# A two-layer decoder step on one core: combine and second norm by tile, x's tiles as they land, four weight units split by two other engines

## The chip, the core and the metric

The kernel runs on one core of one Trainium2 chip. The core has five engines, each with its own instruction stream: TensorE (PE) multiplies matrices into PSUM, VectorE (DVE) and ScalarE (ACT) work elementwise, GpSimd (POOL) does so too and issues the indirect transfers, and SyncE (SP) issues transfers only. They meet through semaphores. Transfers go over the queues of SP, ACT and POOL. The metric is the device time of one execution in microseconds.

## The reference

One step of a decoder trunk: 512 prompt tokens and 8 sample tokens (520 rows of 1024 columns), two layers, float32.

```python
for l in range(DEPTH):
    proj = jnp.einsum('btd,de->bte', x, w_in[l])          # 1024 -> 3584 columns, ten parts
    xa, ga, qb, fb, vb, gb, qc, kc, vc, gc = jnp.split(proj, pts, axis=-1)
    ya, h_new, conv_new = _rglru_mixer(xa, ga, ...)       # convolution of 4 taps, gates, a linear recurrence
    yb, sb_new = _hgrn2_mixer(qb, fb, vb, gb, ...)
    yc, sc_new = _retention_mixer(qc, kc, vc, gc, ...)
    y_mix = jnp.einsum('bte,ed->btd', jnp.concatenate([ya, yb, yc], axis=-1), w_out[l])
    x = _layernorm(ALPHA * x + y_mix, ln1_g[l], ln1_b[l])
    x = _layernorm(ALPHA * x + _moe(x, ...), ln2_g[l], ln2_b[l])   # 16 experts, 2 per token
```

## The kernel before, in words

x lies in SBUF as five tiles: four of 128 prompt rows (tiles 0 to 3) and one of the 8 sample rows (tile 4). A layer runs in stages. TensorE transposes x tile by tile into PSUM, ScalarE copies each to `xsT` (the high half) and VectorE subtracts to get the low half; products are made of three matmuls of halves. Then come 14 parts of the input projection and four of the output projection, each of two weight units (28 and 8 units of 128x1024). The mixers' elementwise work lies between them on VectorE, ScalarE and POOL. After the first norm the router sorts tokens, POOL scatters rows to DRAM (`xd`), and 8 pairs of experts run over 24 weight units each. Their outputs go to `yd` in DRAM, POOL fetches two rows per token back, and the rows are added to x and normed.

A weight unit is loaded by SP into one of six `raw` slots and split into a high and a low half in one of four `ws` slots, for which TensorE's `m_used` must have freed the slot. For the projections POOL does both halves (`mixer_parts`, L468 and L470); for the experts ScalarE makes the high half (L1212) and VectorE the low half (L1842).

What sets the order is each engine's program, written out by hand, with one hardware loop over the layers (`Fori(0, DEPTH)`) on each engine and counters that depend on the loop's register. Around the change:

- At the start ACT issues `ident`, x and all tables; VectorE waits for x (L1341) and reports all its tiles, then waits for the tables, casts `lev` (L1345) and goes into the layer. SP writes a block of zeros to `yd`, loads units 0 and 1, waits for the tables, loads four more units and then the small parameters (37 loads, L378 to L396). VectorE makes a few constants from them (L1373 to L1407), and only then does ScalarE empty the first projected part `xa` (L960).
- TensorE's PSUM has two halves that alternate by `turn()`; a half is given back by the engine that reads it. In the transposes that is VectorE after the low half (L1365).
- After the experts, in the tail: ScalarE scales the first fetched row of each token (L1289), VectorE adds both (L1902, L1904) for all five tiles, then all statistics (`column_stats`, L1678), one `bn_aggr` per tile, one square root for all tiles on ScalarE (L1293), one reciprocal, then ScalarE scales tile by tile in `NORM_ORDER` (L1297) and VectorE multiplies and adds gain and bias (L1707, L1709); tile 3 is done by POOL (L492, L494), ahead of its first weight units of the next layer.

```python
for t in range(TILES):                                   # VectorE, in the pass over the experts
    dve.wait_ge(s["got_scaled"], (before + rnd) * TILES + t + 1)
    STT(x[0:r, t, :], x[0:r, t, :], keep_x[0:r, 0:1], landed[2 * t][0:r, :], ALU.mult, ALU.add)
    STT(x[0:r, t, :], landed[2 * t + 1][0:r, :], weight[0:r, t, 1:2], x[0:r, t, :], ALU.mult, ALU.add)
...
for i in range(2):                                       # VectorE, after the passes
    column_stats(i, 2)
norm_stats(2, 2)
for t in VECTOR_TILES:
    gain(t, lngb2)
```

## Time and profile before

| what | value |
|---|---|
| median of 3 runs | 1720.19 us (1717.39 to 1724.79) |
| the profiled execution's own time | 1724.69 us |
| its span | 1722.9 us |
| busy PE, DVE, ACT, POOL | 1328.8, 1034.9, 734.2, 357.6 us (77%, 60%, 43%, 21%) |
| chain of waits, by engine | PE 45%, DVE 22%, issue 12%, ACT 8% |
| moved from and to HBM | 278.45 MB read, 50.70 MB written |

In the rows below a line number is that of the kernel before. A timeline row gives when an instruction, or several alike, began, how long they were busy, the engine, the line, what was written from what, how many they are, and in brackets how long the engine had stood idle and what released it. "issue" means that nothing in the profile held the engine. SPq, ACTq and POOLq are the sequencers of these engines, on which transfers are issued; the time of such a row is that of issuing. Only one pass over the experts runs in each layer.

### The profile page before, as it was taken

Reading aid. Unit: us, or ns where it says so; the run is one execution under the profiler, and the core shown is the slowest. Engines: PE = TensorE matmul, PEld = TensorE weight load, DVE = VectorE, ACT = ScalarE, POOL = GpSimd, SP = SyncE. Lnnn points to the kernel's source line nnn. Section 1 sums busy time; section 2 is a strip of 40 time slices with the busy share of each in tenths; the row PEclk is TensorE's granted clock in tenths of the full one; section 3 lists DMA queues with packets and bytes.
Section 4 is the critical chain, followed back from the end, with each engine's and each line's share of the span. In section 5 each row is a group of like instructions: output and inputs, shape, how many; then the busy total and the mean of one; then the engine's idle time right before and its main releaser. Section 6 shows DMA issues by size and latency. Waiting matters only on the chain.

```text
span 1722.9 us, 24082 instructions
## 1 busy us (share of the span) xinstructions
PE 1328.8 (77%) x8114; PEld 1160.7 (67%) x8115; DVE 1034.9 (60%) x1245; ACT 734.2 (43%) x787; POOL 357.6 (21%) x207
## 2 busy tenths in 40 slices
PE   4886998979509999999049589898784399999970
PEld 4876878869407777777049588787782287777750
DVE  2368251552437888887563962616425388888857
ACT  1132120210218888887213322121102388888852
POOL 3440162502120000000255312435111200000012
PEclk9995887979859999999569868788896599999995
DMA  6640131314058999998426301312230699999942
GB/s 188 215 152 16 50 112 40 110 36 140 1 221 304 390 376 393 401 390 294 115 79 191 111 26 40 98 57 94 64 111 0 243 365 395 394 389 390 401 171 107
DMA packets 179896, 330.30 MB, mean 192 GB/s; under 512 B 44632, under 2 KB 115968, under 8 KB 179680
## 3 DMA queue, kind: packets, MB, share of 16 engines
q1 hardware_dynamic: 134960, 256.76, 41.1%
q10 hardware_dynamic: 39984, 55.36, 9.2%
q0 software_dynamic: 4864, 17.04, 2.6%
q8 instruction: 50, 0.82, 0.2%
q14 instruction: 38, 0.31, 0.1%
HBM read 278.45 MB, written 50.70 MB: 191 GB/s over the span
## 4 chain that ended last, share of the span: by engine, by line
PE 45%; DVE 22%; issue 12%; ACT 8%; DVEq 4%; DMA 4%; ACTq 2%; SPq 1%; POOL 1%; POOLq 0%
PE ps L571 12%; PE ps L879 8%; PE ps L774 6%; DVE ws L1842 4%; PE ps L856 4%; PE ps L579 3%; ACT ws L1212 2%; DVE x L1709 2%; DVE ws_more L1842 2%; PE ps L628 1%; PE ps L720 1%; DVE x L1707 1%; DMA xd<-x,di 1%; PE ps L838 1%; PE ps L747 1%
## 5 line engine op out<-in xcount | busy, mean ns | idle before, releaser
L571 PE MATMUL ps<-xsT,ws 128*128 128x260 f32 x2112 | 273.7, 294 | 12.8 <-ACTq L963 6.9
L571 PEld LDWEIGHTS ps<-xsT,ws 128*128 128x128 f32 x2112 | 270.9, 201 | 14.8 <-issue 13.1
L856 PE MATMUL ps<-ws,XeT 128*128 128x512 f32 x1152 | 276.6, 396 | 1.1 <-DVE XeT L1848 1.1
L856 PEld LDWEIGHTS ps<-ws,XeT 128*128 128x128 f32 x1152 | 215.7, 190 | 47.5 <-issue 1.9
L470 POOL TENSOR_TENSOR ws<-raw,ws 128x1024 fp32r<-128x1024 f32 x72 | 184.3, 2560 | 10.6 <-issue 0.5
L1842 DVE TENSOR_TENSOR ws<-raw,ws 128x1024 fp32r<-128x1024 f32 x128 | 152.0, 1222 | 19.0 <-ACT ws L1212 18.6
L468 POOL TENSOR_SCALAR ws<-raw 128x1024 fp32r<-128x1024 f32 x72 | 88.0, 1222 | 343.0 <-PE ps L571 177.8
L521 POOL DMA_INDIRECT raw_a<-yd,do x6 | 5.8, 962 | 642.0 <-DMA yd<-yb 640.8
L1212 ACT ACTIVATE ws<-raw 128x1024 fp32r<-128x1024 f32 x128 | 129.0, 1055 | 19.2 <-PE ps L879 15.6
L774 PE MATMUL ps<-ws,xsT 128*128 128x256 f32 (+1 forms) x960 | 119.7, 289 | 11.0 <-DVE xsT L1672 11.0
L774 PEld LDWEIGHTS ps<-ws,xsT 128*128 128x128 f32 (+1 forms) x960 | 113.3, 177 | 17.0 <-DVE xsT L1672 11.5
L1842 DVE TENSOR_TENSOR ws<-raw_a,ws 128x1024 fp32r<-128x1024 f32 x96 | 112.0, 1219 | 3.5 <-ACT ws L1212 3.2
L1212 ACT ACTIVATE ws<-raw_a 128x1024 fp32r<-128x1024 f32 x96 | 98.6, 1057 | 13.6 <-PE ps L856 13.6
L879 PE MATMUL ps<-ws,hT 128*128 128x512 f32 x384 | 95.9, 399 | 0.0
L579 PE MATMUL ps<-ws,xsT 128*128 128x256 f32 (+1 forms) x720 | 90.9, 290 | 5.5 <-DVEq L1593 3.8
L879 PE MATMUL ps<-ws_more,hT 128*128 128x512 f32 x384 | 94.9, 396 | 0.0
L856 PE MATMUL ps<-ws_more,XeT 128*128 128x512 f32 x384 | 94.6, 395 | 0.0
L579 PEld LDWEIGHTS ps<-ws,xsT 128*128 128x128 f32 (+1 forms) x720 | 85.4, 177 | 11.1 <-issue 4.6
L1848 DVE TENSOR_TENSOR XeT<-ps,XeT 128x1024 fp32r<-128x1024 f32 x32 | 39.1, 1222 | 80.9 <-ACT XeT L1225 80.9
L838 PE MATMUL ps<-tab,Xe 128*128 128x128 f32 x256 | 37.0, 293 | 65.4 <-DMA Xe<-xd 65.3
L555 PE MATMUL ps<-tab,x 128*128 128x128 f32 (+1 forms) x80 | 16.1, 377 | 88.9 <-DVEq L1710 49.6
L879 PEld LDWEIGHTS ps<-ws_more,hT 128*128 128x128 f32 x384 | 72.2, 188 | 17.1
(345 smaller groups left out, 2077.9 us busy)
## 6 DMA issues: line engine op xcount, KB each, us to landing
raw<-in_exp_w_up SPq DMA_DIRECT2D x96, 512.0 KB, 8.3
raw<-in_exp_w_gate SPq DMA_DIRECT2D x64, 512.0 KB, 8.1
raw<-in_w_in SPq DMA_DIRECT2D x56, 512.0 KB, 4.0
raw_b<-in_exp_w_gate SPq DMA_DIRECT2D x48, 512.0 KB, 8.6
raw_a<-in_exp_w_down SPq DMA_DIRECT2D x48, 512.0 KB, 4.8
raw_b<-in_exp_w_down SPq DMA_DIRECT2D x48, 512.0 KB, 7.4
xd<-blank SPq DMA_DIRECT2D x32, 512.0 KB, 4.9
raw_a<-in_exp_w_up SPq DMA_DIRECT2D x32, 512.0 KB, 8.2
```

Source lines behind the costliest of these rows:

```text
L468: nc.gpsimd.tensor_scalar(dst[0], raw[:, slot, :], 1.0, 0.0, ALU.mult, ALU.add)
L470: nc.gpsimd.tensor_tensor(dst[1], raw[:, slot, :], dst[0].bitcast(f32), ALU.subtract).then_inc(s["m_low"], 1)
L571: op = nc.tensor.matmul(ps[:, b + 2 * c + th, 0:HALF], w[a][:, k, c * P:(c + 1) * P], xsT[:, bb, 4 * half + k, th * HALF:(th + 1) * HALF], ...
L579: op = nc.tensor.matmul(ps[0:r, b + t % 4, 256 * (t // 4):256 * (t // 4) + 256], xsT[:, bb, 4 * half + k, t * P:t * P + r], w[a][:, k, :], ...
L774: op = nc.tensor.matmul(ps[0:r, b + t % 4, 256 * (t // 4):256 * (t // 4) + 256], ysT[:, bb, 4 * half + k, t * P:t * P + r], w[a][:, k, :], ...
L838: op = nc.tensor.transpose(ps[:, 2 * e + k // 4, (k % 4) * P:(k % 4) * P + SLOTS], rows[:, k, :], ident)
L856: op = nc.tensor.matmul(ps[:, 2 * e + m, :], XeT[:, bb, e, 2 * q + kk, :], w[a][:, kk, :], start=q + kk + i3 == 0, stop=q == 3 and kk == 1 ...
L879: op = nc.tensor.matmul(ps[:, 4 + 2 * e + half, :], hT[:, e, bb, q, :], expert_split(k0, a)[:, half * 512:half * 512 + 512], start=q + i3 ...
L1212: nc.scalar.activation(expert_split(k, 0), expert_raw(k), ACT.Copy).then_inc(s["w_high"], 1)
L1709: TT(x[0:r, t, :], x[0:r, t, :], gb[0:r, 1, :], ALU.add)
L1842: TT(expert_split(k, 1), expert_raw(k), expert_split(k, 0).bitcast(f32), ALU.subtract)\
L1848: TT(XeT[:, 1, e].rearrange("p k c -> p (k c)"), ps[:, 2 * e:2 * e + 2, :].rearrange("p b c -> p (b c)"), XeT[:, 0, e].rearrange("p k c -> ...
```

## The change

- The loop over the layers is written out on all five engines: counters become constants.
- At the start, ACT issues only `ident` and x, the sample tile first, and each prompt tile has a semaphore of its own. TensorE takes the tiles in the order 4, 0, 1, 2, 3 (`TAIL_ORDER`), each when it has landed. The tables go out on POOL's queue after x has landed; `lev` is loaded as bytes; `ident_bf` is gone.
- The first four weight units of a layer (`FIRST_UNITS`) are split by ScalarE (`first_highs`) and VectorE (`first_lows`): in layer 0 after x's transposes, in layer 1 ahead of the tail of layer 0. POOL begins with unit 4.
- SP issues the small parameters after unit 3 rather than after unit 5, as 25 loads rather than 37. The zero block for `yd` goes out ahead of unit 8, and the zero blocks for `xd` in layer 0 only.
- The tail goes tile by tile in `TAIL_ORDER`: add, statistics, aggregate, square root, reciprocal, and beside these the scaling and gain of the tile before. POOL's `gain` of tile 3 goes to VectorE.

The diff, cut to its core:

```diff
+FIRST_UNITS = SPLIT_SLOTS
+PARAMETERS = 2 + DEPTH + 2 * (2 + CONV_W - 1) + 2 * 2 * 2 + 2 + 1
+TAIL_ORDER = (4, 0, 1, 2, 3)
...
+        def unit_low(engine, l, k):
+            if k < FIRST_UNITS:
+                engine.wait_ge(s["first_low"], l * FIRST_UNITS + k + 1)
+            else:
+                engine.wait_ge(s["m_low"], l * (MIX_UNITS - FIRST_UNITS) + k - FIRST_UNITS + 1)
...
+                load(convb[:], A["conv_b"][l].rearrange("(c p) -> p c", p=P))
+                load(lam[:], A["rglru_lambda"][l].rearrange("(c p) -> p c", p=P))
+                for d in range(DEPTH):
+                    load(lbl[:, d, :], A["hgrn_lb_logits"][d].rearrange("(c p) -> p c", p=P))
...
+                    load(convw[:, c, :], A["conv_w"][l, :, cs].rearrange("j p -> p j"))
                     for jj in range(CONV_W - 1):
-                        sp.dma_start(csst[:, c, jj, :], A["state_conv"][l, :, jj, cs].rearrange("n p -> p n"),
-                                      allow_slow_non_contiguous=True).then_inc(s["params_loaded"], 16)
+                        load(csst[:, c, jj, :], A["state_conv"][l, :, jj, cs].rearrange("n p -> p n"))
+                    load(h0[:, c, :], A["state_rglru_h"][l, :, cs].rearrange("n p -> p n"))
...
+                    for hh in range(2):
+                        pr = slice(64 * hh, 64 * hh + 64)
+                        load(gw[pr, gate, :, pr], A[w][l, hh::2, :, :].rearrange("c i j -> i c j"))
+                        load(gbias[pr, gate, :], A[bb][l, hh::2, :].rearrange("c j -> j c"))
...
-                    if k == 2:
-                        sp.wait_ge(s["tables_loaded"], 64)
-                    if k == RAW_SLOTS:
+                    if k == FIRST_UNITS:
+                        if l == 0:
+                            sp.wait_ge(s["zeroed"], 1)
                         parameters(l)
...
+                    if l == 0 and k == 8:
+                        sp.dma_start(yd_v[N_EXPERTS].rearrange("s (c d) -> s c d", c=4),
+                                     blank[:].unsqueeze(1).to_broadcast([SLOTS, 4, 256])).then_inc(s["blanked"], 16)
                     for half in range(2):
                         load_mixer(l, pairs, k, w_in_v[l, :, 4 * half:4 * half + 4, c:c + 256])
-                        if 8 <= k < 8 + N_EXPERTS:
+                        if l == 0 and 8 <= k < 8 + N_EXPERTS:
...
-                if k < SPLIT_SLOTS:
-                    wait_apart(pool, s["e_used"], pairs * PAIR_UNITS + PAIR_UNITS - EXPERT_SPLIT_SLOTS + k + 1)
-                else:
-                    wait_apart(pool, s["m_used"], l * MIX_UNITS + k - SPLIT_SLOTS + 1)
+                wait_apart(pool, s["m_used"], l * MIX_UNITS + k - SPLIT_SLOTS + 1)
...
+            for t in range(4):
+                pool.wait_ge(x_loaded[t], 16)
+            pool.dma_start(tab[:, P:TABLE_W], A["tables"][:, P:TABLE_W]).then_inc(s["tables_loaded"], 16)
+            pool.dma_start(lev[:], A["levels"]).then_inc(s["tables_loaded"], 16)
+            pool.dma_start(rw[:], A["router_w"].rearrange("(k p) e -> p k e", p=P)).then_inc(s["tables_loaded"], 16)
+            pool.dma_start(rb[:], A["router_b"].rearrange("(e o) -> e o", o=1)).then_inc(s["tables_loaded"], 16)
...
+                def fetch(passes):
+                    wait_apart(pool, s["out_rows"], passes)
+                    for e in range(2):
+                        wait_apart(pool, ye_out[e], passes * (PAIRS * 16) + 16)
+                    for t in TAIL_ORDER:
+                        r = rows_of(t)
+                        for j in range(2):
...
-                gain(lngb2, "ln2_scaled", 64, "x_tile_ready_g")
+                        fetch(pool.snap(before + rnd))
+                fetch(pool.value_load(passes_i[0:1, l + 1:l + 2], min_val=1, max_val=DEPTH * PASSES))
...
-                for t in range(TILES):
+                for t in TAIL_ORDER:
                     r = rows_of(t)
                     b = turn()
-                    wait_apart(pe, *tile_done("x_tile_ready", l, t))
+                    if l:
+                        pe.wait_ge(s["x_tile_ready"], (l - 1) * TILES + TAIL_ORDER.index(t) + 1)
+                    elif t < 4:
+                        pe.wait_ge(x_loaded[t], 16)
+                    pe.sem_inc(s["waits_apart"], 1)
...
+            def first_highs(l, pairs):
+                for k in range(FIRST_UNITS):
+                    act.wait_ge(mixer_raw_loaded[k], l * (MIX_UNITS // RAW_SLOTS * 16) + 16)
+                    act.wait_ge(s["e_used"], pairs * PAIR_UNITS + (PAIR_UNITS - EXPERT_SPLIT_SLOTS + k + 1))
+                    nc.scalar.activation(mixer_split(k, 0), raw[:, k, :], ACT.Copy).then_inc(s["first_high"], 1)
...
+                def scale_first(t, passes):
+                    r = rows_of(t)
+                    act.wait_ge(got[t], passes * 32)
+                    nc.scalar.activation(landed[2 * t][0:r, :], landed[2 * t][0:r, :], ACT.Identity, scale=weight[0:r, t, 0:1])\
+                        .then_inc(s["got_scaled"], 1)
+                def scale_tile(t, i):
+                    r = rows_of(t)
+                    act.wait_ge(s["mv_ready"], l * (TILES + 1) + i + 2)
+                    nc.scalar.activation(lnrs[0:r, t, 0:1], mv[0:r, t, 1:2], ACT.Sqrt, bias=eps[0:r, 0:1]).then_inc(s["std_ready"], 1)
+                    act.wait_ge(s["lnrs_ready"], l * (TILES + 1) + i + 2)
+                    nc.scalar.activation(x[0:r, t, :], x[0:r, t, :], ACT.Identity, bias=lnrs[0:r, t, 1:2],
+                                         scale=lnrs[0:r, t, 0:1]).then_inc(s["ln2_scaled"], 1)
...
+                    first_highs(l + 1, act.snap(done * PAIRS))
+                for i, t in enumerate(TAIL_ORDER + (None,)):
+                    if t is not None:
+                        scale_first(t, done)
+                    if i > 0:
+                        scale_tile(TAIL_ORDER[i - 1], i - 1)
...
-            dve.wait_ge(s["x_loaded"], TILES * 16)
-            dve.sem_inc(s["x_tile_ready"], TILES - 1)
-            dve.sem_inc(s["x_tile_ready_g"], 1)
-            dve.wait_ge(s["ident_loaded"], 16)
-            dve.wait_ge(s["tables_loaded"], 64)
-            nc.vector.tensor_copy(lev[:], Z[:, 0:len(LEVELS) * P])
-            V.tensor_copy(before_bf[:], table("before"))
-            V.tensor_copy(ident_bf[:], ident)
-            dve.drain()
-            dve.sem_inc(s["tables_ready"], 1)
...
+            def first_lows(l):
+                for k in range(FIRST_UNITS):
+                    dve.wait_ge(s["first_high"], l * FIRST_UNITS + k + 1)
+                    TT(mixer_split(k, 1), raw[:, k, :], mixer_split(k, 0).bitcast(f32), ALU.subtract).then_inc(s["first_low"], 1)
...
+                def add_rows(t, i, passes):
+                    r = rows_of(t)
+                    dve.wait_ge(s["got_scaled"], passes * TILES + i + 1)
+                    STT(x[0:r, t, :], x[0:r, t, :], keep_x[0:r, 0:1], landed[2 * t][0:r, :], ALU.mult, ALU.add)
+                    dve.drain()
+                    STT(x[0:r, t, :], landed[2 * t + 1][0:r, :], weight[0:r, t, 1:2], x[0:r, t, :], ALU.mult, ALU.add)
...
+                    first_lows(l + 1)
+                dve.wait_ge(s["ln_loaded"], l * 64 + 64)
+                for i, t in enumerate(TAIL_ORDER + (None,)):
+                    if t is not None:
+                        r = rows_of(t)
+                        add_rows(t, i, done)
+                        for h in range(2):
+                            V.bn_stats(stats[0:r, t, 6 * h:6 * h + 6], x[0:r, t, h * 512:(h + 1) * 512])
                         dve.drain()
-                        dve.sem_inc(s["combined"], 1)
-                for i in range(2):
-                    column_stats(i, 2)
-                norm_stats(2, 2)
-                dve.wait_ge(s["ln_loaded"], l * 64 + 64)
-                for t in VECTOR_TILES:
-                    dve.wait_ge(s["ln2_scaled"], l * TILES + NORM_ORDER.index(t) + 1)
-                    gain(t, lngb2)
-                    dve.sem_inc(s["x_tile_ready"], 1)
+                        V.bn_aggr(mv[0:r, t, :], stats[0:r, t, 0:12])
+                        dve.drain()
+                        dve.sem_inc(s["mv_ready"], 1)
+                    if i > 0:
+                        u = TAIL_ORDER[i - 1]
+                        dve.wait_ge(s["ln2_scaled"], l * TILES + i)
+                        gain(u, lngb2)
+                        dve.sem_inc(s["x_tile_ready"], 1)
+                    if t is not None:
+                        dve.wait_ge(s["std_ready"], l * (TILES + 1) + i + 2)
+                        V.reciprocal(lnrs[0:r, t, 0:1], lnrs[0:r, t, 0:1])
+                        dve.drain()
+                        STT(lnrs[0:r, t, 1:2], mv[0:r, t, 0:1], -1.0, lnrs[0:r, t, 0:1], ALU.mult, ALU.mult)
+                        dve.drain()
+                        dve.sem_inc(s["lnrs_ready"], 1)
```

ScalarE's stream at the start, before; `tab` holds the tables with `ident` in its first columns, `rw` and `rb` are the router's, `mixer` takes `levels`:

```order
L913 DMA tab<-in_tables 128x128
L915 DMA x<-in_x_prompt 128x1024 x4
L916 DMA x<-in_x_sample 8x1024
L917 DMA tab<-in_tables 128x3136
L918 DMA mixer<-in_levels 128x768
L919 DMA rw<-in_router_w 128x8x16
L920 DMA rb<-in_router_b 16x1
```

And now, down to the first weight units' high halves (`ws<-raw`):

```order
L923 DMA tab<-in_tables 128x128
L924 DMA x<-in_x_sample 8x1024
L926 DMA x<-in_x_prompt 128x1024 x4
L942 TENSOR_LOAD passes_i [waits passes_known]
L942 ISA x2
L949 ACT_TABLE_LOAD
L949 ACTIVATE xsT<-ps 128x8x8 [waits xT_ps]
L949 ACTIVATE xsT<-ps 128x8x128 [waits xT_ps] x4
L933 ACTIVATE ws<-raw 128x1024 [waits e_used,mixer_raw_loaded0]
```

The tables have left this stream, the sample tile stands first, and the splits follow the five copies to `xsT`.

SP's stream in layer 0, from the last weight units ahead of the parameters, before:

```order
L352 ISA [waits v_split]
L352 DMA raw<-in_w_in 128x4x256
L378 ISA
L378 DMA convw<-in_conv_w 128x4x1
L380 ISA
L380 DMA convb<-in_conv_b 128x1
L381 DMA lam<-in_rglru_lambda 128x1
L383 DMA lbl<-in_hgrn_lb_logits 128x1 x2
```

And now, from unit 3 on:

```order
L363 DMA raw<-in_w_in 128x4x256 [waits v_split]
L383 DMA convb<-in_conv_b 128x2x1 [waits zeroed]
L383 DMA lam<-in_rglru_lambda 128x2x1
L383 DMA lbl<-in_hgrn_lb_logits 128x2x1 x2
L383 DMA convw<-in_conv_w 128x4x1
L383 DMA csst<-in_state_conv 128x8x1 x3
L383 DMA h<-in_state_rglru_h 128x8x1
```

The parameters now follow unit 3 and wait for `zeroed`; a load of `convb`, `lam` or `lbl` fetches both column blocks at once.

VectorE's stream in the tail, from the statistics on, before:

```order
L1678 BN_STATS stats<-x 128x6 x4
L1678 BN_STATS stats<-x 8x6
L1695 BN_AGGR mv<-stats 128x2 x4
L1695 BN_AGGR mv<-stats 8x2
L1699 RECIPROCAL lnrs<-lnrs 128x5 [waits std_ready]
L1701 SCALAR_TENSOR_TENSOR lnrs<-mv,lnrs 128x5
L1913 REGISTER_ALU
L1707 TENSOR_TENSOR x<-x,lngb 128x1024 [waits ln2_scaled,ln_loaded]
L1709 TENSOR_TENSOR x<-x,lngb 128x1024
```

And now, in the middle of the tail, from tile 0's additions to tile 1's (`lnrs` holds the norm's scale and shift, `lngb` its gain and bias, `raw_a` the fetched rows):

```order
L1868 SCALAR_TENSOR_TENSOR x<-x,keep_x,raw_a 128x1024 [waits got_scaled]
L1870 SCALAR_TENSOR_TENSOR x<-raw_a,weight,x 128x1024
L1955 BN_STATS stats<-x 128x6 x2
L1957 BN_AGGR mv<-stats 128x2
L1737 TENSOR_TENSOR x<-x,lngb 8x1024 [waits ln2_scaled]
L1739 TENSOR_TENSOR x<-x,lngb 8x1024
L1967 RECIPROCAL lnrs<-lnrs 128x1 [waits std_ready]
L1969 SCALAR_TENSOR_TENSOR lnrs<-mv,lnrs 128x1
L1867 REGISTER_ALU
```

The statistics stand between the additions of one tile and the gain of the tile before it, and each tile has a reciprocal of its own.

## Rows read from the trace of the kernel before

**Rows 1.** Page, part 5: line, engine, operation, shapes, count; busy us, mean ns; idle before.

```profile
L470 POOL TENSOR_TENSOR ws<-raw,ws 128x1024 fp32r<-128x1024 f32 x72 | 184.3, 2560 | 10.6 <-issue 0.5
...
L1842 DVE TENSOR_TENSOR ws<-raw,ws 128x1024 fp32r<-128x1024 f32 x128 | 152.0, 1222 | 19.0 <-ACT ws L1212 18.6
...
L468 POOL TENSOR_SCALAR ws<-raw 128x1024 fp32r<-128x1024 f32 x72 | 88.0, 1222 | 343.0 <-PE ps L571 177.8
...
L1212 ACT ACTIVATE ws<-raw 128x1024 fp32r<-128x1024 f32 x128 | 129.0, 1055 | 19.2 <-PE ps L879 15.6
```

**Rows 2.** Timeline of the start: start us, us, engine, line, operation, count [idle before, releaser].

```profile
11.14 3.65 PE L555 MATMUL ps<-tab,x 128*128 128x128 f32 x16 [11.14 <-DVEq L1341]
...
17.67 1.04 POOL L468 TENSOR_SCALAR ws<-raw 128x1024 fp32r<-128x1024 f32 x1 [16.12 <-DMA raw<-in_w_in]
...
19.46 2.15 DVE L1345 CAST lev<-mixer 128x768 uint8<-128x768 f32 x1 [17.15 <-DMA rb<-in_router_b]
...
24.10 1.22 DVE L1365 TENSOR_TENSOR xsT<-ps,xsT 128x1024 fp32r<-128x1024 f32 x1 [1.38 <-issue]
...
32.33 25.56 PE L571 MATMUL ps<-xsT,ws 128*128 128x260 f32 x192 [1.02 <-DVEq L1366]
...
50.67 0.16 DVE L1373 SCALAR_TENSOR_TENSOR lamt<-lam 128x2 f32<-128x2 f32 x1 [18.51 <-DMA flag<-in_layer_flag]
...
63.46 0.60 ACT L960 ACTIVATE mixer<-ps 128x520 f32<-128x520 f32 x1 [11.81 <-DVEq L1408]
...
64.77 24.75 PE L571 MATMUL ps<-xsT,ws 128*128 128x260 f32 x192 [6.88 <-ACTq L963]
```

**Rows 3.** Timeline, SyncE's loads (SPq) at the start and, last row, at the boundary.

```profile
4.03 17.79 SPq L352 DMA_DIRECT2D raw<-in_w_in  x6
...
22.00 0.38 SPq L378 DMA_DIRECT2D convw<-in_conv_w  x1
...
48.57 0.45 SPq L396 DMA_DIRECT2D flag<-in_layer_flag  x1
...
824.67 12.03 SPq L387 DMA_DIRECT2D csst<-in_state_conv  x3
```

**Rows 4.** Timeline of the boundary between the layers.

```profile
822.76 0.96 POOL L521 DMA_INDIRECT raw_a<-yd,do  x1 [0.30 <-issue]
...
829.22 1.15 ACT L1289 ACTIVATE raw_a<-raw_a,weight 128x1024 f32<-128x1024 f32 x1 [11.86 <-DMA raw_a<-yd,do]
...
830.40 1.28 DVE L1902 SCALAR_TENSOR_TENSOR x<-x,keep_x,raw_a 128x1024 f32<-128x1024 f32 x1 [20.32 <-ACT raw_a L1289]
...
839.67 1.15 ACT L1289 ACTIVATE Xe<-Xe,weight 128x1024 f32<-128x1024 f32 x1 [3.09 <-DMA Xe<-yd,do]
...
842.54 1.28 ACT L1293 ACT_TABLE_LOAD   x1 [0.69 <-issue]
...
849.63 6.01 DVE L1678 BATCH_NORM_STATS2 stats<-x 128x6 f32<-128x512 f32 x10 [3.20 <-issue]
...
859.73 3.32 DVE L1709 TENSOR_TENSOR x<-x,lngb 128x1024 f32<-128x1024 f32 x1
...
875.00 3.20 DVE L1709 TENSOR_TENSOR x<-x,lngb 8x1024 f32<-8x1024 f32 x1
...
883.09 1.22 DVE L1365 TENSOR_TENSOR xsT<-ps,xsT 128x1024 fp32r<-128x1024 f32 x1 [4.89 <-issue]
...
891.13 47.53 PE L571 MATMUL ps<-xsT,ws 128*128 128x260 f32 x384 [1.19 <-DVEq L1366]
```

**Rows 5.** Timeline of the end.

```profile
1678.35 1.15 ACT L1289 ACTIVATE raw_a<-raw_a,weight 128x1024 f32<-128x1024 f32 x1 [10.04 <-DMA raw_a<-yd,do]
...
1716.80 1.23 DVE L1709 TENSOR_TENSOR x<-x,lngb 128x1024 f32<-128x1024 f32 x1
...
1720.70 0.54 ACTq L1303 DMA_DIRECT2D out_y_sample<-x  x1
```

**Rows 6.** Chain of waits, in order of time: start us, us, what.

```profile
1668.34 2.63 DMA yd<-yb
```

More of the change, by code:

```diff
@@ L1302, in _ @@
-            act.wait_ge(*tile_done("x_tile_ready", DEPTH, TILES - 1))
-            act.dma_start(o_ys.rearrange("b o d -> (b o) d"), x[0:DEC_BATCH, 4, :]).then_inc(s["out_done"], 16)
+                        with act.If(most > rnd * SLOTS + SLOTS):
+                            again = act.snap(before + rnd + 1)
+                            for t in TAIL_ORDER:
+                                scale_first(t, again)
+                done = act.value_load(passes_i[0:1, l + 1:l + 2], min_val=1, max_val=DEPTH * PASSES)
```

207 lines of the change are left out of this document (88 added, 119 removed).

## The prediction

> **What bounds the kernel now.** I read the page first: TensorE is busy 77% of the span, so the time is TensorE's work plus the stretches in which it waits. The chain of waits then shows where these lie, and the timeline of each shows what ends them. Three of them are touched by the change.
>
> The start: TensorE makes its first transposes only at 11.1 us, when all of x has been reported to VectorE, and its first projection at 32.33 us [rows 2]. Between them stands VectorE, which at 19.46 is released by the last table (`rb`), casts `lev`, and only then lowers x's first tiles. After two parts of the projection TensorE stops again, from 57.9 to 64.77: ScalarE can't empty `xa` before 63.46, because the small parameters, whose last load (`flag`) SyncE issues at 48.57, reach VectorE at 50.67 [rows 2, 3].
>
> The boundary of the layers: the last expert output lands, POOL fetches rows, VectorE adds all five tiles, then all statistics, then all gains; its last gain ends at 878.2, and the next layer's projection starts at 891.13 [rows 4]. Until then TensorE has only x's transposes to do.
>
> The end: the same tail without a next layer, from 1678.35 to the last output at 1720.70 [rows 5].
>
> **The start, step by step.** *Removed:* the wait for all of x, for the tables, the `lev` cast; POOL's split of units 0 to 3. *Added:* four ScalarE copies and four VectorE subtractions. A copy of 128x1024 takes 1.06 us on ScalarE and a subtraction 1.22 on VectorE; the same pair took POOL 1.22 + 2.56 [rows 1]. x's last tile has landed at 11.1 [rows 2]; in the new order it shares the engines with four weight units and not with a blank write, so I keep 11.1. Then TensorE 1.83 (half of the 3.65 for two tiles [rows 2]), ScalarE 1.06, VectorE 1.22, and the first low half another 1.22: with 0.3 for handing over, the projection starts at 16.7. Unit 0 must be there by 14; before, it was there at 17.6 with the blank write ahead of it [rows 2], which as a bound makes the start 19.9. From 16.7 two parts take 25.56 [rows 2], to 42.3.
>
> The third part needs the parameters, so this wait decides. SyncE now issues 25 loads and not 37, after weight unit 3. The first unit goes out at 4.03 as before [rows 3], so the first parameter at about 5.9. Before, 36 steps took 48.57 - 22.00 = 26.6 us, 0.74 each [rows 3]. At that pace the last goes out at 24.4. But they now run beside x, weights and tables, and three such loads beside other traffic took 12.03, 4.0 each [rows 3]. If that traffic lasts to 20 us (before, the tables were in at 19.4 [rows 2]), four are out by then and the other 21 take 15.5, to 36. I take 30, between the two, landed at 32 (2.1 from issue to VectorE [rows 2, 3]). From there to ScalarE's read took 12.8 and to TensorE another 1.3 [rows 2]: 46.1. Part three starts at 46 where it started at 64.77: **18.8 us less**; with the ends of the parameters 12.6 (52.2) and 22.5 (42.3, no wait left).
>
> The tables now go out from POOL's queue once x is in, 1.6 MB at about 11.5. They are wanted by VectorE and ScalarE before the parameter sums, near 32; before, they took to 19.4 when issued beside x [rows 2], 15 us in all, and 11.5 + 15 = 26.5 is early enough. If that cover goes, each us past 32 is a us. POOL's own next work, unit 4, can't start before TensorE has used unit 0 (16.7 + 6.4), so nothing else is queued behind it. `lev` and `ident_bf` cost nothing: nobody waits for them any more. The 16 blank writes that layer 1 loses were beside weights that wait for TensorE: nothing.
>
> **The boundary.** POOL fetches in the same place, but tile 4 takes the first two issues. An issue and its gap take 0.96 + 0.30, so tile 0's second issue moves from 822.76 to 825.3, and ScalarE reads it 6.5 us later as before [rows 4]: 831.7, done 832.8. Then comes one table load, 1.28 [rows 4], and the first square root and its small steps, for which I allow 0.8: at 834.9 VectorE starts tile 0. One tile costs VectorE two additions (1.28 each [rows 4]), two statistics (6.01 / 10 each [rows 4]), two gains (1.23 each [rows 5]), and about 1.2 for the aggregate, the reciprocal, the drains and the hand-overs: 2.6 + 1.2 + 2.5 + 1.2 = 7.5. The fetches arrive 3.5 us apart (829.22 to 839.67 for three [rows 4]), so they are not late. ScalarE's scaling of one tile lies beside VectorE's addition of the next. Four tiles bring 864.9; the last tile's scaling is uncovered (1.2), its gain 2.6: 868.7, where before the end was 878.2. What is saved is the idle 3.2 ahead of the statistics and gains of 3.2 to 3.3 that stood beside POOL's gain and weight splits [rows 4] and now take 1.23; against it POOL's tile moves to VectorE, 2.6.
>
> Then VectorE enters the next layer. It idled 4.89 there after the loop's jump back and 1.38 at the program's start [rows 2, 4]; layers are now written out, so I take 1.4, to 870.1 (4.9 is the other end, 3.5 worse). Tiles 4 and 0 already wait in PSUM. Tile 1 and then tile 3 use the same half of PSUM, each needing TensorE 1.83, ScalarE 1.06, VectorE 1.22 and 0.4 of hand-over, 4.5; with 0.3 for tile 4 that is 9.3: projection at 879.4 and not 891.13, **11.7 us less**. The first four units are split while the rows are fetched: ScalarE stood idle for 11.86 ahead of the first scaling [rows 4], and 4 x 1.06 and a table load lie in that, so they cost nothing; if the weights came late, at most 4 us would show.
>
> **The end.** By the same steps VectorE ends 868.7 - 829.22 = 39.5 after the first scaling: 1678.35 + 39.5 = 1717.9. But the last output is now a full tile: 0.5 to issue and 2.6 to write (a 512 KB store took 2.63 [rows 6]) give 1721.0 against 1722.9: **1.9 us less**. If each tile showed a round trip to ScalarE it would be 6 us more than before, and 4 less if the small steps hide.
>
> Sum: 18.8 + 11.7 + 1.9 = 32.4. The profiled execution took 1724.69 (span 1722.9), so its own time would be 1692.3; the runs' median is 1720.19, 4.5 lower, hence **1688**. Constants in place of loop registers I count as zero.
>
> **A rule that speaks against it.** The csst loads needed 4.0 us each while POOL's row fetch was running, and 0.74 was the mean at the start [rows 3]. The Trainium skill, "DMA: Bandwidth & Descriptors", section "Queues, rings and completion order", says that each DMA engine goes round-robin over the queues that have work, one packet of a queue at a time. The trace agrees: a queue of four-byte pieces crawls beside queues of 4 KB rows. By that rule the parameters, moved to the front beside x and the tables, would be the thing that comes late.
>
> **Rivals.** (1) *Parameters starve.* For: 12.03 us for three of them [rows 3]. Against: x and the four units are only as much data as before the tables landed at 19.4. At 1.7 us each the last goes out at 48, part three starts where it did, and only 13.6 remain: 1707 (chance 0.12). At 4.0 each it goes out at 106, part three starts at about 122, 57 late, less 13.6: 1764, slower. It turns slower past 2.3 us each (0.03). (2) *The tail shows ScalarE.* If the square root and scaling of each tile (1.15 for the scaling, as in the fetch's row [rows 4], 2 us with the root and two hand-overs) don't lie beside VectorE's work, four tiles in two layers give back 16: 1704 (0.09). For it: a wait more per tile; against: the order puts 4 us of other work between. (3) *All covers hold.* No parameter wait and no first-tile wait: 1677 (0.08). (4) *The moves are absorbed:* the rest of layer 0 waits for something that doesn't shift (18.8 lost), and half of the boundary comes back (6): 1712 (0.04). Against it: from 90 us on the chain alternates between TensorE, VectorE and ScalarE, and no wait on a weight load stands in it.
>
> **How the numbers follow.** My forecast has 0.64, with a range of its own of 1679 to 1698 from the ends of the parameter wait. The range 1674 to 1706 takes in rivals 2 and 3 and half of rival 1; left out are the rest of it, the slower case and 4. About 0.5% is what a measurement of this kernel can tell from no change, 8.6 us. Faster than 1711.6: 0.64 + 0.12 + 0.09 + 0.08 = 0.93; within: 0.04; slower: 0.03.
>
> **What would show it.** First projection near 17 and third part near 46 in the timeline; VectorE's seven-step pattern of 7.5 us a tile with no wait on ScalarE inside; the next layer's projection some 48 us after ScalarE's first scaling of a full fetched tile, where it was 61.9 (891.13 - 829.22); the last chain step a full-tile output. Wrong would be: `flag` landing after 45, a VectorE wait of over 1 us in each tile, or a gap over 4 us before the next layer's first subtraction.

## The result and the profile after

The changed kernel took 1704.76 us (median of 4 runs, 1703.29 to 1705.9), the kernel before 1722.16 beside it (4 runs, 1717.39 to 1724.79): a ratio of 0.9909, 95% interval 0.9885 to 0.9933. Timed again later with other kernels it took 1701.59 against 1723.72, 0.9871 (0.9849 to 0.9893). So it is faster, by 17 to 22 us; the forecast was 1688, 32.4 less than before, and 1704.76 lies at the slow end of the range 1674 to 1706.

The span went from 1722.9 to 1704.0 us. Cut at four events of the timeline (TensorE's first gate matmul, the last expert store of each layer, the first projection of layer 1), it reads:

| stretch, us | before | after | after, second profile | forecast of the difference |
|---|---|---|---|---|
| start to the gates of layer 0 | 89.36 | 80.87 | 78.77 | -18.8 |
| gates to the last store of layer 0 | 728.04 | 728.90 | 728.61 | 0 |
| that store to layer 1's projection | 73.73 | 65.61 | 65.46 | -11.7 |
| projection to the last store of layer 1 | 777.21 | 774.51 | 773.66 | 0 |
| that store to the end | 54.56 | 54.11 | 54.60 | -1.9 |

Of the forecast's 32.4 us the first profile lacks 13.5: 10.3 at the start, 3.6 at the boundary and 1.4 at the end are missing, and the two layers' bodies give 1.8 that were not forecast.

The start in the timeline of the changed kernel (start us, us, engine, line, operation, count, in brackets the idle time before and what ended it), beside [rows 2, 3]:

```profile
12.43 9.44 SPq L383 DMA_DIRECT2D csst<-in_state_conv  x3
...
16.57 25.77 PE L582 MATMUL ps<-xsT,ws 128*128 128x260 f32 x192 [3.90 <-DVE ws L1376]
...
22.52 0.23 DVE L1400 CAST before_bf<-tab 128x128 bf16<-128x128 f32 x1 [2.69 <-DMA rb<-in_router_b]
...
23.27 3.23 SPq L383 DMA_DIRECT2D csst<-in_state_conv  x3
...
34.13 0.59 SPq L401 DMA_DIRECT2D flag<-in_layer_flag  x1
...
36.37 0.16 DVE L1403 SCALAR_TENSOR_TENSOR lamt<-lam 128x2 f32<-128x2 f32 x1 [13.62 <-DMA flag<-in_layer_flag]
...
38.74 1.04 POOL L473 TENSOR_SCALAR ws<-raw 128x1024 fp32r<-128x1024 f32 x1 [25.55 <-DMA raw<-in_w_in]
...
40.29 2.40 POOL L475 TENSOR_TENSOR ws<-raw,ws 128x1024 fp32r<-128x1024 f32 x1 [0.51 <-DMA raw<-in_w_in]
40.37 2.34 DVE L1426 TENSOR_TENSOR lamt<-lamt 128x2 f32<-128x2 f32 x1
...
55.02 0.60 ACT L974 ACTIVATE mixer<-ps 128x520 f32<-128x520 f32 x1 [17.68 <-DVEq L1438]
...
56.26 24.78 PE L582 MATMUL ps<-xsT,ws 128*128 128x260 f32 x192 [13.91 <-ACTq L977]
...
80.87 3.67 PE L609 MATMUL ps<-mixer,gw 128*128 128x260 f32 x16
```

TensorE's first projection starts at 16.57, as forecast (16.7), where it started at 32.33. The third part, forecast for 46, starts at 56.26, and the reader can see two delays. First, SyncE gets rid of three `csst` loads in 9.44 us, while the tables are under way (they are in at 22.52), and of the next three in 3.23; so `flag` goes out at 34.13 and not at 30 (at 32.01 in the second profile). Second, from `flag` at VectorE to ScalarE's copy it takes 55.02 - 36.37 = 18.65 us, not 12.8. VectorE's instructions in between work on 128x2 numbers and mostly take 0.16; but the one of 40.37 lasts until 42.71, and POOL's subtraction, started just before it, until 42.69. POOL splits units 4 to 7 back to back here, and each time one of VectorE's small instructions stands still until POOL's instruction is over: eight of them take 0.92 to 2.34 us, 11.3 more in all than at 0.16 each. The change itself puts these splits there: SyncE loads unit 4 only behind the parameters now, and POOL has waited 25.55 us for it when it begins at 38.74.

The boundary, beside [rows 4]; the store from which it is counted stood here in the kernel before:

```profile
817.40 0.35 ACTq L1249 DMA_DIRECT2D yd<-yb  x1
```

And in the changed kernel:

```profile
809.77 0.35 ACTq L1279 DMA_DIRECT2D yd<-yb  x1
...
815.98 4.63 DVE L1376 TENSOR_TENSOR ws<-raw,ws 128x1024 fp32r<-128x1024 f32 x4 [13.52 <-ACT ws L933]
816.06 1.98 POOL L523 DMA_INDIRECT raw_a<-yd,do  x1 [0.31 <-issue]
818.35 1.96 POOL L523 DMA_INDIRECT raw_a<-yd,do  x1 [0.30 <-issue]
...
827.31 1.15 ACT L1223 ACTIVATE raw_a<-raw_a,weight 128x1024 f32<-128x1024 f32 x1 [7.00 <-DMA raw_a<-yd,do]
...
830.68 1.28 DVE L1868 SCALAR_TENSOR_TENSOR x<-x,keep_x,raw_a 128x1024 f32<-128x1024 f32 x1 [0.20 <-issue]
...
838.29 1.28 DVE L1868 SCALAR_TENSOR_TENSOR x<-x,keep_x,raw_a 128x1024 f32<-128x1024 f32 x1 [0.19 <-issue]
...
866.02 0.22 DVE L1391 TENSOR_TENSOR xsT<-ps,xsT 128x64 fp32r<-128x64 f32 x1 [1.14 <-issue]
...
875.38 9.78 PE L582 MATMUL ps<-xsT,ws 128*128 128x260 f32 x66 [2.40 <-DVEq L1392]
```

From the store to the first scaling of a full tile it takes 827.31 - 809.77 = 17.5 us (11.8 before, forecast 14.3). Tile 0's two fetch issues, beside VectorE's four subtractions for the units, take 1.98 and 1.96 us and not 0.94. From then on things go as forecast: VectorE takes 838.29 - 830.68 = 7.6 us a tile (7.5), idles 1.14 at the layer's entry (1.4), and the projection starts 875.38 - 866.02 = 9.4 later (9.3).

The end, beside [rows 5, 6]: the same fetch without a next layer.

```profile
1649.89 0.35 ACTq L1279 DMA_DIRECT2D yd<-yb  x1
...
1657.10 0.96 POOL L523 DMA_INDIRECT raw_a<-yd,do  x1 [0.31 <-issue]
...
1662.24 1.15 ACT L1223 ACTIVATE raw_a<-raw_a,weight 128x1024 f32<-128x1024 f32 x1 [3.83 <-DMA raw_a<-yd,do]
...
1699.10 1.23 DVE L1739 TENSOR_TENSOR x<-x,lngb 128x1024 f32<-128x1024 f32 x1
```

Here tile 0's second issue takes 0.96, and the tile is scaled 12.35 us behind the store (10.0 before; with tile 4's two issues ahead of it, 12.5 by the forecast's terms).

### The profile page after: what moved, and what is told of

Its sections match the earlier page's. It is cut to its first block, busy times and chain, and to the rows that moved or that the text cites. A ratio compares the mean times of both kernels' runs of the same rounds, so it can differ in the third digit from the quotient of the medians.

```text
span 1704.0 us, 23141 instructions
## 1 busy us (share of the span) xinstructions
PE 1328.0 (78%) x8114; PEld 1158.6 (68%) x8114; DVE 1044.7 (61%) x1268; ACT 746.5 (44%) x804; POOL 323.9 (19%) x190
## 4 chain that ended last, share of the span: by engine, by line
PE 46%; DVE 22%; issue 12%; ACT 8%; DVEq 4%; DMA 3%; ACTq 2%; SPq 2%; POOL 1%; POOLq 0%
PE ps L582 12%; PE ps L889 8%; PE ps L784 6%; DVE ws L1881 4%; PE ps L866 4%; PE ps L590 3%; ACT ws L1242 2%; DVE ws_more L1881 2%; PE ps L638 2%; PE ps L730 2%; SPq L383 1%; DVE x L1739 1%; DVE x L1737 1%; DMA xd<-x,di 1%; PE ps L848 1%
## 5 line engine op out<-in xcount | busy, mean ns | idle before, releaser
L475 POOL TENSOR_TENSOR ws<-raw,ws 128x1024 fp32r<-128x1024 f32 x64 | 163.6, 2556 | 11.8 <-issue 2.9
L473 POOL TENSOR_SCALAR ws<-raw 128x1024 fp32r<-128x1024 f32 x64 | 81.6, 1275 | 371.9 <-issue 346.4
L1242 ACT ACTIVATE ws<-raw 128x1024 fp32r<-128x1024 f32 x128 | 129.0, 1055 | 19.2 <-PE ps L889 15.6
L784 PE MATMUL ps<-ws,xsT 128*128 128x256 f32 (+1 forms) x960 | 121.0, 290 | 10.6 <-DVE xsT L1702 10.6
L784 PEld LDWEIGHTS ps<-ws,xsT 128*128 128x128 f32 (+1 forms) x960 | 114.6, 178 | 16.8 <-issue 11.1
L523 POOL DMA_INDIRECT yb<-yd,do x4 | 3.5, 872 | 641.7 <-DMA yd<-yb 641.1
L590 PEld LDWEIGHTS ps<-ws,xsT 128*128 128x128 f32 (+1 forms) x720 | 81.6, 169 | 10.1 <-DVEq L1623 4.4
L866 PEld LDWEIGHTS ps<-ws_more,XeT 128*128 128x128 f32 x384 | 72.2, 188 | 16.9
```

Source lines behind the costliest of these rows:

```text
L473: nc.gpsimd.tensor_scalar(dst[0], raw[:, slot, :], 1.0, 0.0, ALU.mult, ALU.add)
L475: nc.gpsimd.tensor_tensor(dst[1], raw[:, slot, :], dst[0].bitcast(f32), ALU.subtract).then_inc(s["m_low"], 1)
L590: op = nc.tensor.matmul(ps[0:r, b + t % 4, 256 * (t // 4):256 * (t // 4) + 256], xsT[:, bb, 4 * half + k, t * P:t * P + r], w[a][:, k, :], ...
L784: op = nc.tensor.matmul(ps[0:r, b + t % 4, 256 * (t // 4):256 * (t // 4) + 256], ysT[:, bb, 4 * half + k, t * P:t * P + r], w[a][:, k, :], ...
L866: op = nc.tensor.matmul(ps[:, 2 * e + m, :], XeT[:, bb, e, 2 * q + kk, :], w[a][:, kk, :], start=q + kk + i3 == 0, stop=q == 3 and kk == 1 ...
L1242: nc.scalar.activation(expert_split(k, 0), expert_raw(k), ACT.Copy).then_inc(s["w_high"], 1)
```

## Experiments

Each edit is made in the changed kernel, except where said. Times are medians, ratios are against the kernel before. The interval of a single edit often overlaps the changed kernel's own; so the verdict on an edit rests on the stretch that it touches, read from its profile. Such a stretch varies without any edit of it: the gates start at 78.8 to 80.9 in the six profiles with the changed kernel's start, and the boundary takes 63.1 to 66.6 in the seven with its boundary. Differences are given to the changed kernel's first profile (80.87 and 65.6).

**The start: three single edits.**

```
+ if l == 0 and k == FIRST_UNITS:
+     pool.wait_ge(s["params_ready"], 1)     # in POOL's split of a unit
```

> One wait is added to the changed kernel: in layer 0 GpSimd splits no unit before the layer's small parameters are ready. Theory (GpSimd's splits hold VectorE's 128x2 instructions): from the flag at VectorE to ScalarE's copy takes about 7 us, as the same instructions take in layer 1 of the changed kernel (8.9 less a table load of 1.28 and one held instruction of 0.8), where it was 18.65; ScalarE copies at about 43.5; unit 4 is split at about 47 and TensorE starts its third part there, not at 56.26; 9 us faster, about 1696. Rival (the chain is long by itself, or the flag alone is late): ScalarE still copies at about 55, GpSimd starts after it, the third part moves to 58 or later; 2 us slower, about 1707.

```profile
34.65 0.16 DVE L1405 SCALAR_TENSOR_TENSOR lamt<-lam 128x2 f32<-128x2 f32 x1 [12.70 <-DMA flag<-in_layer_flag]
...
42.01 0.60 ACT L976 ACTIVATE mixer<-ps 128x520 f32<-128x520 f32 x1 [6.39 <-DVEq L1440]
...
46.27 25.86 PE L584 MATMUL ps<-xsT,ws 128*128 128x260 f32 x192 [3.83 <-POOL ws L477]
```

1692.07 us, 0.9841 (0.9813 to 0.987). The chain takes 42.01 - 34.65 = 7.4 us in place of 18.65 with the same instructions, so the 11.3 us of standing still are gone, although POOL starts unit 4 later (at 42.23). The third part starts at 46.27, the gates come 8.9 earlier. So POOL's splits made the chain long. The Trainium skill, "SBUF — State Buffer", section "Who interferes with whom", has the rule: VectorE and GpSimd share one pair of ports, which is an exclusive lock, and a VectorE instruction with two inputs in SBUF contends with a GpSimd instruction that reads SBUF. The trace agrees: the instruction of 40.37 has two inputs in SBUF, and its 0.16 us became 2.34, up to the end of POOL's instruction.

```
- for t in range(4): pool.wait_ge(x_loaded[t], 16)
+ pool.wait_ge(s["params_loaded"], PARAMETERS * 16)
  pool.dma_start(tab[:, P:TABLE_W], ...)     # and lev, rw, rb
# waits for the tables: VectorE's behind u_ready, ScalarE's before the gates
```

> The changed kernel with GpSimd's four loads of the tables issued only when all parameters have landed, and the waits for the tables moved behind the convolution on VectorE and before the gates on ScalarE. Theory (the 1.6 MB of tables compete with the 4-byte elements of csst): the first three csst issues take about 3 to 4 us as the second three do (3.23), not 9.44; the flag is issued at about 28, not 34.13; the chain behind it starts 6 us earlier, the third part at about 50; about 1699. Rival (SP's own queue holds them back: 512 KB weight pieces ahead, and 1024 elements each): the first three still take over 8 us, the flag is issued at 33 to 35, the third part stays at about 56, about 1705.

```profile
12.38 3.55 SPq L383 DMA_DIRECT2D csst<-in_state_conv  x3
...
27.91 0.59 SPq L401 DMA_DIRECT2D flag<-in_layer_flag  x1
...
38.66 0.61 ACT L972 ACTIVATE mixer<-ps 128x520 f32<-128x520 f32 x1 [7.59 <-DVEq L1435]
...
43.21 2.34 POOL L475 TENSOR_TENSOR ws<-raw,ws 128x1024 fp32r<-128x1024 f32 x1 [8.81 <-issue]
```

1694.6, 0.9855 (0.9826 to 0.9885). The first three `csst` go out in 3.55 us and `flag` at 27.91: it was the tables, not SyncE's own queue. The third part came even earlier than expected, at 45.70, for a reason I had not seen: POOL stood still for 8.81 us between the halves of unit 4 just behind its own table loads, so the chain (8.5 us) was hardly held. The gates start at 70.77.

```
- act.wait_ge(s["params_ready"], l + 1)      # ahead of the copies of xa
```

> The changed kernel without ScalarE's wait for the parameters ahead of its copies of the first part; it writes other columns than VectorE's parameter chain does. Theory (the third part waits for nothing but this chain): ScalarE copies at about 42.5, TensorE's third part starts at about 44 (unit 4 is split at 42.7 already), the chain on VectorE still ends at about 55 and the convolution at about 63, both under TensorE's two parts, and the gates start at about 68.5, not 80.87; 12 us faster, about 1693. Rival (something else holds TensorE, or the convolution then ends last): third part after 50, or gates no earlier than 78; no more than 3 us faster, about 1702 or more.

```profile
16.67 47.59 PE L582 MATMUL ps<-xsT,ws 128*128 128x260 f32 x384 [3.91 <-DVE ws L1375]
...
71.25 5.41 PE L609 MATMUL ps<-mixer,gw 128*128 128x260 f32 x16 [6.99 <-DVEq L1450]
```

1696.72, 0.9864 (0.9838 to 0.9891). All four parts (384 matmuls) run without a break from 16.67 to 64.3. Then TensorE waits 6.99 us for VectorE's convolution, because the parameter chain, still held, ends at about 59, and the convolution behind it takes 12.2 us beside POOL's splits, where it takes 6.7 in the changed kernel. So the wait moved to its real owner: gates at 71.25, not at 68.5.

Each of the three gives 9 to 10 us at the gates, and they are links of one path. All three together (here SyncE, not POOL, loads the tables, behind unit 5):

> The changed kernel with the three edits of the start alone: ScalarE's copies do not wait for the parameters, GpSimd splits nothing in layer 0 before they are ready, SP loads the tables behind unit 5. Theory (the start lost what the forecast had there): gates at about 65, 16 us before the changed kernel's 80.9, and all of it is still there at the end; 16 us under the changed kernel measured beside it. Rival (a later stretch of layer 0 gives part back, because GpSimd's units and the blanks come later): gates at 65, but from the gates to the last store over 732 us; 8 to 12 us under the changed kernel.

1686.02, 0.9775 (0.9756 to 0.9795), 15.6 under the changed kernel in the same group. The gates start at 65.05, 15.8 and 13.7 earlier than in the changed kernel's two profiles, and the rest of layer 0 takes 729.84: what the start gains is there at the end.

**The boundary.** In the kernel before, only the loops over the layers are written out:

```
- with dve.Fori(0, DEPTH) as l:              # on all five engines
+ for l in range(DEPTH):
- passes_i[0:1, bass.ds(l, 1)]
+ passes_i[0:1, l:l + 1]
```

> The kernel before with its loop over the layers written out on all engines, and nothing else. Theory (the layers written out give the shorter gap at the boundary and the 2.7 us of layer 1's body that were not forecast): VectorE's gap before layer 1's first instruction is about 1.1 us, not 4.89, the projection after it moves by the same, and layer 1 from its projection to its last store takes about 774.5, not 777.2; 5 to 6 us faster in all, about 1716. Rival (these come from the new tail and from the blanks that layer 1 no longer writes): the gap and layer 1's 777.2 stay, within 1 us of before, about 1721.

```profile
815.26 1.83 SPq L387 DMA_DIRECT2D csst<-in_state_conv  x3
...
817.89 0.35 ACTq L1249 DMA_DIRECT2D yd<-yb  x1
...
877.87 1.22 DVE L1365 TENSOR_TENSOR xsT<-ps,xsT 128x1024 fp32r<-128x1024 f32 x1 [0.80 <-issue]
...
885.82 4.40 PE L571 MATMUL ps<-xsT,ws 128*128 128x260 f32 x22 [1.29 <-DVEq L1366]
```

1712.23, 0.9947 (0.9927 to 0.9966). VectorE's gap at the layer's entry is 0.80 (4.89 before), and the boundary takes 885.82 - 817.89 = 67.9 us. Of the 8.1 us that the change gains there, 5.8 come with the loop written out alone, so, if the two add up, the new tail brings only 2.3 (1.4 to 4.8 over the seven profiles), where the forecast had 8.2 for it and 3.5 for the gap. The three `csst` loads, 12.03 us beside the fetch before [rows 3], take 1.83 ahead of it. What the run gained beyond the boundary (10.1 in all by the medians; 6.5 in layer 1's body in the profile, 770.7 in place of 777.2) is taken up below.

```
- if l + 1 < DEPTH: first_lows(l + 1)        # ahead of the first tile
+ if i == 0 and l + 1 < DEPTH:               # behind tile 4's statistics
+     first_lows(l + 1)
```

> The changed kernel with VectorE's four low parts of layer 1 moved from ahead of tile 4's rows to behind tile 4's statistics. Theory (VectorE's subtractions hold GpSimd's fetch issues): the two issues of tile 0 take about 0.95 us each, not 1.98 and 1.96, and tile 0's rows are scaled about 2 us earlier, 15.5 us behind the last store and not 17.5; the low parts, now in the hole, use up most of what that gives, so the time changes by 1 us at most, about 1704. Rival (the issues are long for another reason, or do not set the landing): tile 0 is scaled 17 us or more behind the store.

```profile
806.30 0.35 ACTq L1279 DMA_DIRECT2D yd<-yb  x1
...
812.69 0.97 POOL L523 DMA_INDIRECT raw_a<-yd,do  x1 [0.31 <-issue]
813.97 0.96 POOL L523 DMA_INDIRECT raw_a<-yd,do  x1 [0.30 <-issue]
...
819.18 1.15 ACT L1223 ACTIVATE raw_a<-raw_a,weight 128x1024 f32<-128x1024 f32 x1 [2.19 <-DMA raw_a<-yd,do]
```

1695.06, 0.9819 (0.9779 to 0.9859). The issues take 0.97 and 0.96, so the subtractions had held them. Tile 0 is scaled 12.9 us behind the store, more than the expected 2 earlier: units 6 to 9 are loaded into the raw buffers, six in all, that these subtractions free, so their loads moved away from the fetch as well. What is won is then spent on the subtractions, now in the gap in which VectorE waited for tile 0; the boundary takes 64.1, 1.5 less, which is within the spread without an edit. The kernel in which POOL's splits wait shows the same without an edit here: POOL comes to tile 0's first issue 0.1 us before VectorE's first subtraction, and not 0.1 us after it as in the changed kernel, the two issues take 0.97 and 0.96, tile 0 is scaled 15.0 us behind the store, and the boundary takes 63.1. Most of what the total is lower lies in the layers' bodies, which the edit does not touch (below); so it does in the next run, and nearly half of it in the one after.

```
+ if l and k == FIRST_UNITS:                 # in SP's loop over the units
+     sp.wait_ge(s["x_tile_ready"], (l - 1) * TILES + 2)
```

> The changed kernel with one more wait on SP: in layer 1 units 4 and on are loaded only when two of the five tiles are normalised. Theory (six weight units of 512 KB beside the fetch make tile 0's rows land late): from the start of the second issue of tile 0 to its landing takes about 6 us, as at the end of the kernel (5.1, where no weights are loaded), not 8.96; tile 0 is scaled about 15 us behind the last store, not 17.5, and the projection starts about 2.4 us earlier, 63.2 us behind the store, about 1702. Rival (the lateness is GpSimd's alone): landing stays at 8.5 to 9, boundary 65 to 66, about 1705.

```profile
804.85 0.35 ACTq L1281 DMA_DIRECT2D yd<-yb  x1
...
813.43 1.96 POOL L525 DMA_INDIRECT raw_a<-yd,do  x1 [0.30 <-issue]
...
819.19 1.15 ACT L1225 ACTIVATE raw_a<-raw_a,weight 128x1024 f32<-128x1024 f32 x1 [4.29 <-DMA raw_a<-yd,do]
```

1696.54, 0.984 (0.9802 to 0.9878). Here the issues are still long (1.96), but the rows land 819.19 - 813.43 = 5.8 us after the start of the second and not 9.0, and tile 0 is scaled after 14.3; the boundary takes 61.6, 4.1 less. The view of a stretch's transfers gives the median time from issue to landing, here of the first three fetches of full tiles. At the boundary of the changed kernel:

```profile
raw_a<-yd,do POOLq DMA_INDIRECT x3, 8.4
```

At the boundary of the kernel with SyncE's loads moved:

```profile
raw_a<-yd,do POOLq DMA_INDIRECT x3, 5.4
```

It is 5.1 at the changed kernel's end, where no weights are loaded, and 5.2 with the subtractions moved. So the late tile has two parts: about 2 us of issues held by VectorE (14.3 against the end's 12.35), and about 3 us of landing beside the weights (17.5 against 14.3).

```
- if i > 0: scale_tile(TAIL_ORDER[i - 1], i - 1)
+ if i == 0: scale_tile(t, 0)                # and VectorE's gain of tile 4
+ elif i > 1: scale_tile(TAIL_ORDER[i - 1], i - 1)
```

> The changed kernel with the 8-row tile normalised to its end (deviation, scaling, gain) before ScalarE turns to tile 0's rows. Theory (VectorE waits 5.25 us at the boundary because ScalarE holds tile 4's deviation back until tile 0's rows have come): VectorE starts tile 0 at about the same time, 20 us behind the store, but the 2.6 us of tile 4's gain no longer lie between tiles; the projection starts 3 to 4 us earlier, about 62 us behind the store; at the end the same gives under 1 us; about 1701. Rival (tile 0's landing sets all that follows, and the gain is hidden anyway): boundary 65 to 66, about 1705.

```profile
825.25 1.21 DVE L1741 TENSOR_TENSOR x<-x,lngb 8x1024 f32<-8x1024 f32 x1
...
826.66 1.28 DVE L1870 SCALAR_TENSOR_TENSOR x<-x,keep_x,raw_a 128x1024 f32<-128x1024 f32 x1 [0.20 <-issue]
```

1698.56, 0.9862 (0.983 to 0.9893). Tile 4's gain now lies ahead of tile 0's first addition. The boundary takes 62.3 as expected, 3.3 less, the end 53.75, 0.4 less.

**All together.** The three edits of the start, SyncE's later loads and tile 4 first:

> The changed kernel with five edits together: ScalarE's copies do not wait for the parameters; GpSimd splits nothing in layer 0 before they are ready; the tables are loaded by SP behind unit 5; SP's later loads in layer 1 wait for two tiles; the 8-row tile is normalised to its end first. If the three delays of the start add up (flag 6 us late, chain 11 us held, ScalarE's wait), the flag is issued at about 28, the chain ends at about 38, TensorE runs its four parts from 16.7 to about 64.5 without a gap and the gates start there, 16 us earlier; with 3 to 6 us at the boundary about 1684. If they are one and the same delay, the gates start at about 71 as with each alone, and it comes to about 1692.

```profile
41.94 22.80 DVE L1452 SCALAR_TENSOR_TENSOR mixer<-mixer,convw 128x512 f32<-128x512 f32 x12
41.98 23.17 PE L585 MATMUL ps<-xsT,ws 128*128 128x260 f32 x192 [0.65 <-POOL ws L484]
...
64.98 3.67 PE L612 MATMUL ps<-mixer,gw 128*128 128x260 f32 x16
```

1683.04, 0.9758 (0.9718 to 0.9798): the fastest kernel here, though its interval overlaps that of the three edits of the start alone. TensorE's third part waits 0.65 us, the gates start at 64.98. POOL's splits now lie beside VectorE's convolution, which takes 27 us (37.65 to 64.74) and not 6.7; it ends just as the gates start, so little is left to gain at the start without moving the splits again. The boundary takes 62.25, no less than with tile 4 first alone and 0.7 more than with SyncE's later loads alone: VectorE starts tile 0 at 19.9 us behind the store in both kernels with tile 4 first, because it has work until then, and landing earlier is worth nothing.

**The layers' bodies.** The other two runs of the last group ask whether the gain of layer 1's body belongs to the change.

> The changed kernel itself, timed again beside the two others of this group. Its first profile had the longest layer bodies of all kernels with the same bodies (gates to last store of layer 0 728.9 us, projection to last store of layer 1 774.5; the others 723 to 731 and 768 to 774). If that is what the kernel does, it comes to 1703 to 1707 again with the same stretches. If it was that execution's TensorE clock, the same instructions take 724 to 728 and 769 to 773 now, the start (gates at 80 to 81) and the boundary (65 to 66) stay, and it comes to 1696 to 1701, 22 to 26 below before.

1701.59, between the two ranges. The bodies came out nearly as in the first profile (728.61 and 773.66), so these numbers were not one execution's chance; of the 2.9 us by which the profile is shorter, 2.1 lie in the start (gates at 78.77).

```
- if l == 0 and 8 <= k < 8 + N_EXPERTS:      # blanks of the experts' input
+ if 8 <= k < 8 + N_EXPERTS:
```

> The changed kernel with the blanks of the experts' input written in both layers, as before, instead of in layer 0 alone. Theory (the 2.7 us that layer 1's body gained without being forecast are TensorE's clock, not the blanks): projection to last store of layer 1 stays within 768 to 775, and the time within 2 us of the changed kernel beside it. Rival (the blanks took DMA time from the weights of layer 1): that stretch is 2 to 3 us longer than the changed kernel's beside it, and so is the time.

1701.32, 0.9854 (0.9827 to 0.9881), the time of the changed kernel, but layer 1's body took 777.06, longer as the rival says. I looked at two stretches that are the same work in all kernels, 225 to 300 us and 472 to 500 us behind layer 1's first projection. The columns are the stretch and its length, each engine's busy time and instructions, TensorE's granted clock (1.00 is full speed), the share of DMA and GB/s. The kernel before, and the one with the subtractions moved:

```profile
1116.13:1191.13 75.00, 69.80 (x506) 67.51 (x505) 26.41 (x16) 12.82 (x15) 36.04 (x18) 0.89 0.26 80
1363.13:1391.13 28.00, 26.76 (x109) 21.82 (x110) 17.98 (x17) 20.20 (x21) 0.00 (x0) 0.84 0.56 199
```

```profile
1095.37:1170.37 75.00, 69.17 (x519) 63.41 (x519) 27.93 (x17) 16.94 (x19) 37.32 (x18) 0.96 0.29 87
1342.37:1370.37 28.00, 27.66 (x128) 22.54 (x128) 24.24 (x24) 23.11 (x25) 0.00 (x0) 1.00 0.85 305
```

TensorE is about equally busy in both; what differs is the clock granted to it, 0.89 and 0.84 against 0.96 and 1.00, and the body takes 777.2 us there and 768.2 here. The kernel with the blanks in both layers has 0.89 and 0.85, the changed kernel 0.91 and 0.89 in its first profile; over all thirteen profiles the bodies, from 768 to 777 us, are broadly the longer the lower these two clocks are. The kernel before with its loops written out has the blanks in both layers too, and its body took 770.7 at 0.93 and 1.00. So the 2.7 us go with the clock, and the blanks are not needed for them; no edit sets the clock by itself, so that it is the cause is argued and not shown. Why it is higher in one kernel than in another stays open.

## Why the prediction was wrong

- **The parameter wait is the term that was mis-sized**: 18.8 forecast, 8.5 measured (10.6 in the second profile), outside its own bounds of 12.6 to 22.5. First projection 16.7: right, though two errors cancel in it: the last tile's transposes start at 11.61 and not at 11.1, because they wait for VectorE to give one of PSUM's halves back, and take 1.06 us and not 1.83. `flag` at 30: it went out at 34.13, inside the 24.4 to 36 that I had, because the tables pressed on `csst`; without them 27.91. Chain of 12.8 behind it: 18.65, which is the larger part of the miss (5.9 us, against 4.1 for `flag`; 5.9 and 2.0 in the second profile). I took the 12.8 from the trace of before as the price of the instructions, but they cost 7.4 alone; the rest was POOL already then, whose splits of two units held four of them for 0.91 to 2.23 us each in the trace of before (one is shown below). After, it splits four units there. I had unit 4 wait only for TensorE, from 23.1 on, and asked what was queued behind the tables; I did not see that its load now goes out behind the parameters (POOL begins at 38.74), nor what units 4 to 7 would do to VectorE there.

```profile
54.31 2.38 POOL L470 TENSOR_TENSOR ws<-raw,ws 128x1024 fp32r<-128x1024 f32 x1
54.49 2.23 DVE L1396 TENSOR_TENSOR lamt<-lamt 128x2 f32<-128x2 f32 x1
```

- **The boundary**: 11.7 forecast, 8.1 measured. Tile 7.5 a piece, entry gap 1.4, way to the projection 9.3: each right within 0.3. The step that failed is the first: tile 0 scaled 17.5 us behind the store and not 14.3, 3.2 of the 3.6 missing; from there to the projection it takes 48.1, as forecast (48). I moved tile 0's issues by tile 4's two, and costed the subtractions that I put beside them at nothing, as well as the weight loads that now run beside the fetch. And most of the gain is not the tail's: the written-out loop alone gives 5.8 of the 8.1, where I had 3.5 for it.
- **The end**: 1.9 forecast, 0.5 and 0 measured. The first scaling of a full tile is right (12.35 behind the store, 12.5 forecast: the 39.5 count from the kernel before's scaling and have tile 4's issues in them). From there VectorE takes 38.1 us and not 37.0, because a tile takes 7.6 to 8.1 and not 7.5, and from its last gain to the end it is 3.7 and not 3.1.
- **The range.** The ends of the parameter wait give 1684 to 1694 and not the 1679 to 1698 that stand there; the result is outside both. That it is near rival 2's 1704 is chance, as that rival's mechanism does not show.
- **The rivals.** Starving parameters was half right: the mechanism is there, with 4 us beyond the forecast (6 against the run with the tables moved) and not 19 or 57. ScalarE does not show in each tile; once, ahead of tile 0, VectorE waits 5.25 us for tile 4's deviation, which ScalarE's order holds behind tile 0's rows. The moves were not absorbed: the start's edits bring the gates 13.7 to 15.8 us forward, and the time falls by 15.6.
- **Luck**: layer 1's body came out 2.7 us shorter, with a higher clock and for no reason that I had given; that hides part of the miss.

## What to carry to other kernels

A duration taken from a trace holds for what ran beside it there: before moving a chain of small VectorE instructions, look up what POOL will split beside it in the new place, not only what it waits for. Loads of 4-byte pieces that end on the critical path are better sent before or after a bulk load on another queue than beside it. When a stretch has several covers, undo them one at a time and then all together: each alone gave 9 to 10 us at the start, all three 15.8 against the same profile, and at the boundary the second cover added nothing. Before a difference of a stretch is put down to an edit, see how much that stretch varies between profiles in which it is the same code.
